# A four-layer pooling and gMLP trunk: the pooling mixer without its shift, and a first layer written out step by step

### What is the reference?

```python
sh1, sc1, g1, sh2, sc2, g2 = adaln(c, w_ada[i], b_ada[i])       # silu(c) @ w_ada + b, in six parts
h = rmsnorm(x, norm_mix[i]) * (1 + sc1) + sh1
if i % 2 == 0:                                                  # pooling mixer
    h_ext = concat([pool_hist, h])
    for g, w in enumerate((2, 4, 8, 16)):
        pooled[g] = window_sum(h_ext, w)[group g] / n - h[group g]   # n: how many of the w rows exist
    out = (einsum(pooled, w_grp[j]) * scale[j]) @ w_out[j]
    new_pool.append(h_ext[:, -15:])
else:
    out = gmlp(h)
x = x + g1 * out
h = rmsnorm(x, norm_ffn[i]) * (1 + sc2) + sh2
x = x + g2 * ((silu(h @ w_gate[i]) * (h @ w_up[i])) @ w_down[i])
```

### Which lines change?

Four things change.

1. In the pooling mixer's norm VectorE writes `x * scale * rstd` in bf16 straight to `hT`, and no shift is added: a window mean less the row itself is the same with and without a constant. The last rows of the prompt that are an output get their shift by three small VectorE instructions (`norm_last`). The sample columns of `hT` are zeroed, and the first block's running sum starts in these zeros: one scan per chunk where two scans and a multiplication were.
2. Layer 0 multiplies its conditioning tiles in the order 4 to 7, 0 to 3, 8 to 23 (a "turn" is a place in this order); the shift part is awaited only by the sample rows and the last rows. The blocks of x are loaded at other places among the tiles, and `w_grp` of layer 0 goes into the place of x's last block, so that this block is loaded after the scaling of `w_grp`.
3. Layer 0's mixer is a written-out list of steps (`first_layer`) instead of the general pipeline with held-back stages. The fold stands at the third block. Tiles 20 to 23 move behind it, into the feed-forward part.
4. In the feed-forward part two conditioning tiles stand behind the last gate tile ahead of each down stage (tiles 3 and 7); layer 0 takes four behind tiles 2, 4 and 5, all others three.

```diff
+    ada_order = {0: [4, 5, 6, 7, 0, 1, 2, 3] + list(range(8, 24))}
...
     early = [("out", 0, t) for t in range(4)] + [("ada", 0, t) for t in range(8, 20)]
-    early += [("gate", 0, 0), ("up", 0, 0)] + [("ada", 0, t) for t in range(20, 24)]
-    early += [("gate", 0, 1), ("up", 0, 1)]
+    early += [("gate", 0, 0), ("up", 0, 0), ("gate", 0, 1), ("up", 0, 1)]
...
-            o = lo if b == order[0] else 0.0
-            return [(root(b), 1, o, o + 0.02), (scaled(b), 8, o + 0.08, 0.85), (shifted(b), 8, o + 0.17, 0.95)]
+            if i % 2 == 0 and wh == 0:
+                return [(root(b), 1, 0.0, 0.02), (scaled(b), 8, 0.08, 0.95)]
+            return [(root(b), 1, 0.0, 0.02), (scaled(b), 8, 0.08, 0.85), (shifted(b), 8, 0.17, 0.95)]
...
+    def samples(i):
+        ada_need(i, 0)
+        p.sample_shift(i)
+        p.sample_row(i)
+        p.sample_pool(i)
+        yield
...
-                ada_ahead(i + 1, 3 if t % 3 else 2)
+                ada_ahead(i + 1, 2 if t in (3, 7) else 4 if i == 0 and t < 6 else 3)
...
+    def first_layer():
+        n_a, n_b, pools = norm_a((0, 0)), norm_b(0, 0), pool(0)
+        out, f_a, f_b, g0, g1 = outproj(0), norm_a((0, 1)), norm_b(0, 1), gates(0, 0), gates(0, 1)
+        ada_pop(1)
+        weave(n_a(0))
+        ada_pop(3)
+        weave(n_b(0) + [(ada_part(0, 1), 1, 0.9, 1.0)])
+        weave(pools(0) + within(n_a(1), 0.3, 1.0))
+        p.fold_scale(0)
+        ada_pop(3)
+        weave(within(n_b(1), 0.0, 0.4) + within(pools(1), 0.4, 1.0) + within(n_a(2), 0.3, 1.0))
+        weave([(samples(0), 1, 0.0, 0.0)] + within(n_b(2), 0.0, 0.4) + within(pools(2), 0.4, 1.0)
+              + [(fold(0), 4, 0.2, 0.9)])
+        weave(out(0) + n_a(3) + [(ada_part(0, 2), 2, 0.8, 1.0)])
+        weave(out(1) + within(f_a(0), 0.0, 0.6) + within(n_b(3), 0.0, 0.4) + within(pools(3), 0.4, 1.0) + within(n_a(4), 0.6, 1.0)
+              + [(ada_part(0, 5), 5, 0.1, 1.0)])
+        weave(out(2) + f_a(1) + within(f_b(0), 0.0, 0.5) + within(n_b(4), 0.1, 0.5) + within(pools(4), 0.5, 1.0)
+              + [(ada_part(0, 1), 1, 0.0, 0.0)] + within(g0(0), 0.6, 1.0))
+        weave(out(3) + f_a(2) + within(f_b(1), 0.0, 0.55) + within(g1(0), 0.1, 0.5) + within(g0(1), 0.6, 1.0))
+        weave(out(4) + f_a(3) + within(f_b(2), 0.0, 0.5) + within(g1(1), 0.0, 0.5) + within(g0(2), 0.5, 1.0))
+        weave(within(g1(2), 0.0, 0.5) + f_a(4) + within(f_b(3), 0.0, 0.5) + within(g0(3), 0.5, 1.0))
+        weave(g1(3) + f_b(4))
+        weave(g0(4))
+        weave(g1(4))
...
-            weave(norm_a((0, 0))(0))
-            weave(norm_b(0, 0)(0))
-            p.fold_scale(0)
-            weave(pool(0)(0) + [(fold(0), 4, 0.0, 0.7)])
-            weave(norm_a((0, 0))(1))
-            held = {0: 0, 1: 0, 2: 1, 3: 2, 4: 2}
-            stages = [norm_a((0, 0), 0.6), lambda b: norm_b(0, 0)(b) if b else [], lambda b: pool(0)(b) if b else [],
-                      outproj(0), norm_a((0, 1)), norm_b(0, 1, 0.5), gates(0, 0, 0.6), gates(0, 1)]
-            pipeline(stages, lambda k, b: max(k + b + held[b] - 2, 0), (2, 3, 4))
+            first_layer()
...
-        ada_need(i, 5)
...
-    grp32 = arena[:, 0:2048].rearrange("p (k n) -> p k n", k=8)
-    scaled = R2.bitcast(BF16).rearrange("p (k n) -> p k n", k=8)
+    scaled = tmp.rearrange("p q n -> p (q n)")[:, 0:1024].bitcast(BF16).rearrange("p (k n) -> p k n", k=8)
...
+    def grp32(i):
+
+        where = arena[:, 0:2048] if i else xT[:, 8 * blocks[-1].c0:8 * blocks[-1].c0 + 2048]
+        return where
...
-            if i % 2 == 0 and wh == 0 and b == order[-1]:
-                if c == 0 and i >= 2:
-                    w.wait_ge(*sg.out_np.at(i - 2))
-                act.activation(out=hlast[:, c, :], in_=tmp[:, q, blk.n - 16:blk.n], func=AF.Identity,
-                               bias=sh, scale=1.0).then_inc(*sg.h_new.up("last", i, c))
...
+        def norm_last(i, b, r):
+            n = blocks[b].n
+            for past in x_written(x_of_norm((i, 0)), 7, b):
+                w.wait_ge(*past)
+            w.wait_ge(*sg.mod_new.at(i, 0))
+            if i >= 2:
+                w.wait_ge(*sg.out_np.at(i - 2))
+            dve.tensor_tensor(out=hlast[:, :, :], in0=xb[b][:, :, n - 16:n],
+                              in1=rstd[:, r, n - 16:n].unsqueeze(1).broadcast_to([128, 8, 16]),
+                              op=ALU.mult).then_inc(*sg.last_new.up(i, 0))
+            w.wait_ge(*sg.last_new.at(i, 0))
+            dve.tensor_tensor(out=hlast[:, :, :], in0=hlast[:, :, :],
+                              in1=Amod[:, i % 2, 0, :, 0:1].broadcast_to([128, 8, 16]),
+                              op=ALU.mult).then_inc(*sg.last_new.up(i, 1))
+            w.wait_ge(*sg.last_new.at(i, 1))
+            dve.tensor_tensor(out=hlast[:, :, :], in0=hlast[:, :, :],
+                              in1=mod[:, i % 2, 0:8, 0:1].broadcast_to([128, 8, 16]),
+                              op=ALU.add).then_inc(*sg.last_new.up(i, 2))
...
+            if pool_mix(i, wh):
+                if blk.sample and c == 0:
+                    dve.memset(hT[:, :, 0:NS], 0.0).then_inc(*sg.z_new.up(i, "zero"))
+                if b == order[-1] and c == 0:
+                    norm_last(i, b, r)
+                dve.scalar_tensor_tensor(out=hT[:, c, blk.p0:blk.p0 + blk.n_p], in0=xb[b][:, c, blk.off:blk.n],
+                                         scalar=A[:, 0:1], in1=rstd[:, r, blk.off:blk.n], op0=ALU.mult,
+                                         op1=ALU.mult).then_inc(*sg.z_new.up(i, wh, c, b))
+                return
+            if i % 2 == 0 and b == order[0] and c == 0:
+                w.wait_ge(*sg.acc.at("fold", i, 3))
+            q = tmp_slot((i, wh, c, b), (sg.h_new, (i, wh, c, b)))
...
         def pool_sum(i, b, c):
             g, j = c // 2, c % 2
             win, blk, out = WINDOWS[g], blocks[b], wsum[g]
-            w.wait_ge(*sg.scaled_new.at(i))
-            if g == 3:
-                w.wait_ge(*sg.acc.at("fold", i, 3))
+            if i:
+                w.wait_ge(*sg.scaled_new.at(i))
             h_written(i, b, c)
             if blk.sample:
-                dve.tensor_tensor_scan(out=out[:, j, 0:win], data0=hT[:, c, NS:NS + win], data1=zeros[:, 0:win],
-                                       initial=0.0, op0=ALU.add, op1=ALU.add).then_inc(*sg.sum_new.up(i, c, "head"))
-                w.wait_ge(*sg.sum_new.at(i, c, "head"))
-                dve.tensor_tensor_scan(out=out[:, j, win:blk.n_p], data0=hT[:, c, NS + win:blk.n],
-                                       data1=hT[:, c, NS:blk.n - win], initial=out[:, j, win - 1:win],
-                                       op0=ALU.add, op1=ALU.subtract).then_inc(*sg.sum_new.up(i, c, b, "run"))
-                w.wait_ge(*sg.sum_new.at(i, c, b, "run"))
-                dve.tensor_tensor(out=out[:, j, 0:win - 1], in0=out[:, j, 0:win - 1],
-                                  in1=cvrow("ramp", 16 * g, win - 1), op=ALU.mult).then_inc(*sg.sum_new.up(i, c, b))
+                for region in {1: (), 2: (), 3: ("R2a", "R2b")}[g]:
+                    for past in plan.earlier(region, ("pool", i)):
+                        w.wait_ge(*past)
+                w.wait_ge(*sg.z_new.at(i, "zero"))
+                dve.tensor_tensor_scan(out=out[:, j, 0:blk.n_p], data0=hT[:, c, NS:blk.n],
+                                       data1=hT[:, c, NS - win:blk.n - win], initial=0.0,
+                                       op0=ALU.add, op1=ALU.subtract).then_inc(*sg.sum_new.up(i, c, b))
...
             w.wait_ge(*sg.sum_new.at(i, 2 * g + 1, b))
+            if blk.sample:
+                dve.tensor_tensor(out=wsum[g][:, :, 0:win - 1], in0=wsum[g][:, :, 0:win - 1],
+                                  in1=cvrow("ramp", 16 * g, win - 1).unsqueeze(1).broadcast_to([128, 2, win - 1]),
+                                  op=ALU.mult).then_inc(*sg.sum_new.up(i, "head", g))
+                w.wait_ge(*sg.sum_new.at(i, "head", g))
...
-                w.wait_ge(*sg.slot_in[plan.slot.get(("ada", 0, 3), 0)].at(("ada", 0, 3)))
-            sync.dma_start(out=arena[:, 0:2048], in_=grp_d[i // 2]).then_inc(*sg.grp_in.up(i, by=16))
+                x_late(1, ("ada", 0, 5))
+                w.wait_ge(*sg.slot_in[plan.slot.get(("ada", 0, 7), 0)].at(("ada", 0, 7)))
+            sync.dma_start(out=grp32(i), in_=grp_d[i // 2]).then_inc(*sg.grp_in.up(i, by=16))
             for past in plan.earlier("hist", i):
                 w.wait_ge(*past)
             sync.dma_start(out=hist, in_=hp[i // 2]).then_inc(*sg.hist_in.up(i, by=16))
             if i == 0:
-                x_late(1, ("ada", 0, 6))
-                x_late(2, ("ada", 0, 8))
-                x_late(3, ("ada", 0, 13))
+                x_late(2, ("ada", 0, 1))
+                x_late(3, ("out", 0, 3))
+                w.wait_ge(*sg.scaled_new.at(0))
+                x_late(4, ("ada", 0, 11))
                 sync.dma_start(out=cstt[:, :], in_=cst[:, :]).then_inc(*sg.cst_in.up("cst", by=16))
```

(81 more changed lines are left out.)

### What does the profiler show before the change?

The page is one execution under the profiler, slowest core; times in us unless marked ns, Lnnn a source line. Parts: engine busy times, 40 slices in busy tenths (PEclk is TensorE's granted clock), DMA queues, the critical chain, the costliest instruction groups (busy, mean ns, idle before and its releaser), DMA issues.

```text
span 2646.5 us, 44007 instructions; the slowest of 8 cores (2634.8 to 2646.5 us)
## 1 busy us (share of the span) xinstructions
PE 2484.8 (94%) x15860; PEld 1434.2 (54%) x15860; DVE 1185.0 (45%) x2416; ACT 748.5 (28%) x1405; POOL 137.9 (5%) x264
## 2 busy tenths in 40 slices
PE   2689999999999999999987999999999999999998
PEld 1345555455665555555533555555566655555554
DVE  2773332324776524223279524223277653322427
ACT  2574101012532710110155710110154163011014
POOL 1000000000000000000100000000100000000000
PEclk9889999999999999999988999999999999999999
DMA  9834426244014142541411232531411231122103
GB/s 199 169 76 80 73 41 99 46 72 72 12 21 82 33 72 45 99 73 33 86 28 26 49 72 42 102 74 33 82 33 25 41 56 34 32 49 43 38 9 129
DMA packets 47090, 163.79 MB, mean 62 GB/s; under 512 B 4864, under 2 KB 11136, under 8 KB 45952
## 3 DMA queue, kind: packets, MB, share of 16 engines
q0 software_dynamic: 37440, 136.33, 29.6%
q1 hardware_dynamic: 9440, 24.64, 2.9%
HBM read 288.42 MB, written 10.68 MB: 113 GB/s over the span
## 4 chain that ended last, share of the span: by engine, by line
PE 86%; DVE 5%; DMA 3%; ACT 3%; issue 2%; DVEq 0%; POOL 0%; ACTq 0%; POOLq 0%
PE ps L1011 23%; PE ps L1017 23%; PE ps L1029 22%; PE ps L1002 6%; PE ps L954 4%; PE ps L987 4%; DMA wsl<-t_ada 2%; PE ps L904 2%; DVE tmp L1224 1%; PE ps L892 1%; DVE arena L1299 1%; DVE wk L1375 1%; DMA wsl<-t_down 1%; DVE xT L1239 1%; ACT sq L1077 0%
## 5 line engine op out<-in xcount | busy, mean ns | idle before, releaser
L1011 PE MATMUL ps<-hT,wsl 128*128 128x512 bf16 (+3 forms) x3520 | 687.1, 338 | 1.6 <-ACT hT L1106 1.2
L1017 PE MATMUL ps<-hT,wsl 128*128 128x512 bf16 (+3 forms) x3520 | 686.1, 338 | 0.0
L1029 PE MATMUL ps<-wk,wsl 128*128 128x512 bf16 (+3 forms) x3520 | 647.1, 342 | 16.0 <-DMA wsl<-t_down 14.5
L1416 DVE TENSOR_TENSOR wk<-ps,sq 128x512 bf16<-128x512 f32 (+3 forms) x440 | 257.7, 588 | 899.6 <-PE ps L1017 856.3
L1152 ACT ACTIVATE sq<-ps 128x512 bf16<-128x512 f32 (+3 forms) x440 | 224.3, 513 | 1375.4 <-PE ps L1011 1366.5
L1239 DVE SCALAR_TENSOR_TENSOR xT<-ps,mod,xT 128x512 f32<-128x512 f32 (+2 forms) x640 | 409.9, 641 | 299.7 <-PE ps L1029 240.0
L1029 PEld LDWEIGHTS ps<-wk,wsl 128*128 128x128 bf16 x3520 | 347.2, 99 | 292.5 <-issue 27.5
L1017 PEld LDWEIGHTS ps<-hT,wsl 128*128 128x128 bf16 x3520 | 344.2, 98 | 269.8
L1011 PEld LDWEIGHTS ps<-hT,wsl 128*128 128x128 bf16 x3520 | 342.6, 98 | 269.2 <-issue 3.2
L1002 PE MATMUL ps<-wk,wsl 128*128 128x512 bf16 (+3 forms) x1280 | 253.9, 345 | 8.9 <-DVE wk L1318 8.7
L1077 ACT ACTIVATE sq<-xT 128x512 bf16<-128x512 f32 (+3 forms) x360 | 184.7, 537 | 183.9 <-PE ps L904 127.1
(11 more groups left out here) (72 smaller groups left out, 773.4 us busy)
## 6 DMA issues: line engine op xcount, KB each, us to landing
wsl<-t_ada POOLq DMA_DIRECT2D x96, 512.0 KB, 11.8
wsl<-t_gate POOLq DMA_DIRECT2D x44, 512.0 KB, 7.3
wsl<-t_up POOLq DMA_DIRECT2D x44, 512.0 KB, 9.3
wsl<-t_down POOLq DMA_DIRECT2D x44, 512.0 KB, 10.1
wsl<-t_out POOLq DMA_DIRECT2D x16, 512.0 KB, 10.4
xT<-xt SPq DMA_DIRECT2D x2, 2048.0 KB, 14.7
wsl<-t_v POOLq DMA_DIRECT2D x8, 512.0 KB, 10.0
wsl<-t_u POOLq DMA_DIRECT2D x8, 512.0 KB, 8.6
```

Source lines behind the costliest of these rows:

```text
L1011: ins = pe.matmul(ps[:, pg, 0:n], wcols(("gate", i, t))[:, k, fc * 128:(fc + 1) * 128], hT[:, k, span(b)], start=k == 0, stop=k == 7)
L1017: ins = pe.matmul(ps[:, pu, 0:n], wcols(("up", i, t))[:, k, fc * 128:(fc + 1) * 128], hT[:, k, span(b)], start=k == 0, stop=k == 7)
L1029: ins = pe.matmul(ps[:, p, 0:n], wrows(tile)[:, kk % 2, oc * 128:(oc + 1) * 128], wk[:, kk, span(b)], start=kk == 0, stop=kk == nk - 1)
L1416: dve.tensor_tensor(out=wk[:, wc, span(b)], in0=ps[:, banks.place.get(("up", i, t, fc, b), 0), 0:n], in1=sq[:, sq_ring.place.get(("silu", ...
```

### How long did it take before?

| | before |
|---|---|
| median of 3 runs | 2649.77 us |
| profiled execution | 2648.11 us |
| its span, slowest core | 2646.5 us |
| spans of the 8 cores | 2634.8 to 2646.5 us |
| TensorE matmul busy | 2484.8 us (94%), x15860 |
| VectorE busy | 1185.0 us (45%), x2416 |
| ScalarE busy | 748.5 us (28%), x1405 |
| ScalarE shift of all norms, L1106 | 197.5 us, x320, 630 ns each |
| VectorE scale of all norms, L1224 | 198.3 us, x320, 638 ns each |
| HBM read | 288.42 MB |

### What was predicted before the run?

TensorE was taken as the limit over most of the span, with gains only where it idles. Layer 0's 18 us, layer 2's mixer's 5 and the down tiles' 3 sum to 26: 2649.8 - 26 = 2624 us, range 2602 to 2648.

### Did it help?

New time over old: 0.9831, so faster.

| | before | after |
|---|---|---|
| the runs compared | 2646.73, 2649.77 us | 2603.51, 2603.59 us |
| ratio, with its 95% interval | | 0.9831 (0.9802 to 0.9859) |
| profiled execution, its span | 2648.11, 2646.5 us | 2603.51, 2601.9 us |
| TensorE matmul busy | 2484.8 us | 2478.0 us |
| TensorE not busy | 161.7 us | 123.9 us |

The kernel is 1.7% faster, by 44.6 us of span. TensorE executes the same 15860 matmuls. Of the 44.6 us, 37.8 us are idle time and 6.8 us are matmul time; the mean granted clock of this core rose from 0.980 to 0.983.

What follows compares the result with a forecast made beforehand.

Steps and rivals of the forecast that it cites:

- the down tiles' wait: TensorE's wait for down tiles, 14.5 us in the profile before: the change should give 3 us there.
- Layer 0: Layer 0, where transfers rule and TensorE idles: 18 us from an earlier start and projection work moved ahead.
- the early scale tiles: Layer 0's start: four 512 KB tiles fewer, 11 us; earlier start kept at the second wait, 13 us of it.
- projection work that moves ahead: Layer 0: some projection work moves ahead of the second wait, 5 us.
- Layer 2's mixer: TensorE idles 18 of 80 us, mostly behind ScalarE's squares; removing ScalarE's shifts gives 5 us.
- The other side: Layer 0's written-out steps wait for late blocks of x; TensorE idles some 15 us more, time 2665 us.

Runs made afterwards that it cites:

- the partner kernel: The changed kernel with layer 0's conditioning tiles in natural order, twelve ahead of the second block, without the shift put back: 2629.1 us in one run.

### Why was the prediction right in direction and too small?

**The main cause of the outcome.** The kernel went from 2648 to 2603.5 us, 1.7% faster, in two halves. 21.9 us come from a single conditioning tile moved away from behind gate tile 7: with that move alone the kernel before took 2625.2 us. Gate, up, three conditioning and four down tiles were nine tiles for eight slots, so the fourth down tile was issued only behind the last matmul of gate 7. The other 21.4 us come from layer 0's mixer, where the early scale tiles and the written-out steps, with tiles 20 to 23 moved behind the mixer, gain together what the early tiles alone do not.

**The step that failed: the down tiles' wait, forecast 3 us, measured 21.9 us.** The prediction read TensorE's wait for down tiles, 14.5 us in three pieces, and gave it 3 us without asking what the late tile had waited for. Two things were missed. The wait had one cause, which one tile fewer removes in full: GpSimd stood idle for 26.33 us until gate 7's last matmul freed a slot, and only then issued the tile. And the wait is not the whole price: from the start of each of the three stages the granted clock over 13.3 us was 0.74 instead of 1.00, and the matmuls behind the waits took 7.4 us more. This term was 18.9 us too small, and the whole forecast 18.6 us (26 us against 44.6 us of span); the misses in layer 0 and in layer 2 nearly cancel.

**Layer 0, forecast 18 us, measured 21.4 us.** The size is near, but the way to it is not the predicted one. The prediction gave 13 us to the early scale tiles, because the bytes wanted before the second norm stay the same and an earlier start would be kept at the later wait, and 5 us to projection work that moves ahead. The 13 us do not follow from its own working, which has 11 us at the start and 18 us (136 less 118) at the end. With the scale tiles first but the old pipeline, layer 0's mixer ended at 250.1 us, where it had ended at 249.2 us before: the early start was not kept. With the written-out steps but the natural order it ended at 241.0 us, and with both at 227.7 us. So the early tiles were worth nothing without the steps and 13.3 us with them, and the two terms could not be added as the prediction did.

TensorE works in program order. Between 112 and 136 us it worked 8 us before, because it waited 6.8 us for tile 19 and 7.4 us for tile 20, and the next output projection, which began at 143.1 us without a wait of its own, stood behind them. In the changed kernel it works 22 us there. Tile 20 was moved out of the mixer together with the new steps, and no run separates the two, so how much of the gain is the order of the steps and how much is this move stays open. The early tiles decide when VectorE begins (30 us instead of 55 us with the natural order), and VectorE is busy about 19 of every 20 us from 60 to 100 us and from 120 to 140 us. The missing shift has a share too: put back, it cost about 5 us in layer 0, by one run of the partner kernel.

**Layer 2's mixer, forecast 5 us, measured 0.4 us.** The prediction saw that VectorE was busy 62 of the 80 us and still gave ScalarE's relief a value, as the profile named ScalarE's squares as what TensorE waited for. In the heart of the stretch VectorE was busy 40.8 of 42 us before and after; ScalarE fell from 18 to 9 us, and TensorE's wait for squares became one for VectorE. With the shift put back, this mixer took 215.6 us, without it 215.1 to 216.8 us.

**The other side.** The prediction's danger was that the written-out steps would let TensorE idle for late blocks of x, at 2665 us. That did not happen: TensorE's largest wait up to 240 us that is not for a conditioning tile is 8.5 us in sum, for ScalarE's squares. What TensorE meets first in these steps does matter, though: four conditioning tiles too many ahead of the second block cost 10 to 11 us.

### What carries over to other kernels?

Where weights run through a ring of slots, count the tiles that must be held at once between the last use of one and the first use of the last. Here one more than the slots cost a full load behind a matmul at each pass, and one fewer brought nothing; the issuing engine's idle time named it. Price a wait of TensorE with the clock behind it, here half as much again as the wait. And before an engine's relief is given a value, look at which engine is full in the stretch: here the wait for the relieved one only changed its name.

### What did the hardware show that was not expected?

In the profiled runs of the changed kernel with the natural order of conditioning tiles (eight ahead) and with the old pipeline, two cores kept a lower clock, 0.81, through layer 0's mixer. These are stretches of the kernel with natural order and eight tiles, on core 1 and then on core 7, which ended layer 0's mixer at 241.0 and 252.2 us:

```profile
140.00:160.00 20.00, 18.23 (x93) 9.13 (x94) 19.12 (x36) 11.83 (x19) 0.00 (x0) 1.00 0.72 130
160.00:180.00 20.00, 19.93 (x113) 10.81 (x112) 11.61 (x19) 12.77 (x21) 0.00 (x0) 1.00 0.28 54
```

```profile
140.00:160.00 20.00, 20.00 (x83) 8.92 (x82) 18.98 (x36) 9.92 (x18) 0.00 (x0) 0.81 0.84 137
160.00:180.00 20.00, 20.00 (x99) 10.46 (x97) 10.35 (x17) 14.70 (x23) 0.00 (x0) 0.81 0.21 53
```

Core 7 is busy without a gap in these 40 us and stays at 0.81 until 240 us, while core 1 has full clock at the same place in the same program. The spans of the other runs of these two kernels show cores longer by some 10 to 19 us in the same manner, two or four in most; which ones changes from run to run, and they come in neighbours (0 and 1, 2 and 3, 4 and 5, 6 and 7). Neither of the two runs of the changed kernel compared here shows such cores. It is not these two kernels alone: on the chip that they ran on, the kernel before once had cores 2 and 3 at 2668 and 2669 us, with the six others at 2631 to 2647 us. Nor is it that chip alone: on the other one, in its one trace, the kernel with the natural order and twelve tiles ahead had cores 0, 1, 6 and 7 at 0.81 from 140 to 240 us and the other four at 0.91 to 1.00. What sets it off stays open.
